# Eight layer norms of a two-block transformer kernel: sums that stand inside the last tile's products, an earlier root table, the variance ahead of the subtractions

## The chip, the cores and the metric

One core of a Trainium2 chip. The metric is device time in microseconds, from the start to the end of one execution, as the median over the runs shown. TensorE (PE in the rows) makes the matrix products, VectorE (DVE) and ScalarE (ACT) the elementwise work, GpSimd (POOL) little here, SyncE (SP) issues the loads of weights.

## The reference, cut to what matters

Two layers of a first block (state space scan, differential attention and attention to a memory side by side, merged, projected, normed) are followed by two layers of a second block (feed-forward, a mixer of convolution and attention, feed-forward, each followed by a norm). There are eight layer norms: one in each layer of the first block, three in each layer of the second. All of it is float32.

```python
def _layernorm(t, g, b):                       # first block; layer_norm of the second block is the same
    tf = t.astype(jnp.float32)
    mu = jnp.mean(tf, axis=-1, keepdims=True)
    var = jnp.mean(jnp.square(tf - mu), axis=-1, keepdims=True)
    return (tf - mu) * lax.rsqrt(var + NORM_EPS) * g.astype(jnp.float32) + b.astype(jnp.float32)
...
        out = jnp.einsum('bsd,de->bse', merged, w_out[layer])
        x = _layernorm(DEEPNORM_ALPHA * x.astype(jnp.float32) + out, ln_g[layer], ln_b[layer]).astype(x.dtype)
...
        h = layer_norm(ALPHA * h + 0.5 * swiglu(h, ffn1_w_up[l], ffn1_w_down[l]), ln_g[l, 0], ln_b[l, 0])
        h = layer_norm(ALPHA * h + mix, ln_g[l, 1], ln_b[l, 1])
        h = layer_norm(ALPHA * h + 0.5 * swiglu(h, ffn2_w_up[l], ffn2_w_down[l]), ln_g[l, 2], ln_b[l, 2])
```

## The kernel before, in words

**Layout.** Activations stand transposed: `xT` holds 8 tiles (`KT`) of 128 features by 272 tokens (16 meta tokens and 256; the first block, and what follows the last mixer, use 256). A layer norm therefore sums over partitions, which TensorE does with a matrix of constants.

**Products.** Each float32 operand is split into a rounded high part and a low rest, and a product is three matmuls (`passes`, lines 582 to 584). An output tile of 8 features blocks is 24 matmuls (`proj`), an output tile of the feed-forward's down product 66 in three parts (`u` = 0, 1, 2 with 8, 8 and 6 blocks; tiles `o` = 0 and 1 alternate, so the last part of the last tile is 18 matmuls).

**Weights.** SyncE loads units of 256 columns into two slots of `raw` (a third one in some places). Each unit is two parts of 128 columns. ScalarE makes the high half of a part (`w_hi`, helper line 1086), VectorE the low half (`w_lo`, line 1576; both are called `split`), and only when both parts of a unit are through may SyncE load the next unit into that slot. Four parts are held at a time. All engines run their instructions in the order in which the code is written and wait on semaphores.

**A layer norm.** The work is spread over three engines. `sum_tile` (VectorE, lines 1657 and 1659) adds an output tile to `xT`, which also frees its PSUM bank. After the first four tiles, `sum_first` and `mean_tiles` make a provisional mean, and `centre` takes it off. `first_squares` and `square` (ScalarE) square the tiles. `sum_squares` (VectorE, lines 1684 to 1691) adds up tiles 4 and 5 and the squares of tiles 0 to 5. Then TensorE, in `last_sums` behind all products, makes six sums of two passes each: `off_first` (628) and `square_first` (633) for what was added up, `off_part` (638) and `square_part` (645) for tile 6, the same two for tile 7, and then 30 products on idle data (`keep_warm`, 652). `off_first` with its parts gives the rest of the mean, the other one the mean square.

`layer_norm` goes on from there. ScalarE squares the offset (`off2`); VectorE takes the offset off tiles 0 and 1 (`less_offset(0)`, 1698), makes the variance (1712), takes the offset off tiles 2 and 3; ScalarE takes the root meanwhile; VectorE inverts it (`reciprocal`, 1715), and then, tile by tile, scales (`scaled`, 1701), ScalarE adds the bias and makes `x_hi` (1083), VectorE makes `x_lo` (`lower`, 1706). The low half of the last part of weights (`last_split`) is VectorE's last work of the norm. TensorE starts the next stage with `first_three` (611, 613, 616), three output tiles at once, as the tiles of `x_hi` and `x_lo` come.

The root needs another table in ScalarE than Tanh or Exp; `root_table` takes a root of one column so that the table is there in time. In the first block the root's table is there already.

**Three kinds of norm.** Two follow `project_out` of the first block, two follow `project_out` of the mixer (`M5`), four follow the down product of a feed-forward (the last one is `final`: no split, no `first_three`, the output is turned and stored). In `project_out` the order on VectorE is, for tiles `o` = 4 to 7: `sum_tile`, for `o` = 6 `sum_squares`, then the split of part `o` + 4; on ScalarE: split of part `o` + 4, and from `o` = 5 on the square of tile `o` - 1. Parts 8 to 11 belong to the next stage.

## Time and profile before

| | us |
|---|---|
| median of 3 runs | 2460.07 |
| lowest and highest | 2457.79, 2460.84 |
| span of the profiled execution (first to last instruction) | 2461.1 |
| TensorE busy in it | 2406.2 (98%) |
| VectorE busy in it | 1719.8 (70%) |
| ScalarE busy in it | 1341.3 (54%) |

The only time of the profiled execution that is shown is its span; it lies 1.0 above the median and 0.3 above the highest run. Three views are read: the chain of waits (the work that ended last, followed back, in order of time), the timeline of one engine, and the list of who waited for whom. In a timeline a row starts with the start time and the duration; "x2" is a run of two that overlap; the bracket says how long the engine sat idle and for whom.

### The profile page before, as it was taken

The page shows a single profiled execution, that of the slowest core. Times are in us where ns is not written, and L with a number is a line of the kernel's source. Part 1 is how long each engine was busy: PE and PEld are TensorE (multiplying, and loading weights), DVE is VectorE, ACT ScalarE, POOL GpSimd, SP SyncE. Part 2 cuts the span into 40 slices and gives each one's busy share as a digit, 9 for nine tenths or more (in the row PEclk, how much of TensorE's full clock was granted, in tenths as well). Part 3 has the DMA queues.
Part 4 walks back from the last instruction along what each step waited for, and adds up shares of the span by engine and source line. Part 5 has one row for each costly group of instructions (what it writes and reads, how often), then busy time and mean ns, then how long its engine had stood idle before and what let it go on. Part 6 is the DMA issues. An engine that isn't in the chain of part 4 may idle for free.

```text
span 2461.1 us, 48297 instructions
## 1 busy us (share of the span) xinstructions
PE 2406.2 (98%) x18906; PEld 2303.5 (94%) x18906; DVE 1719.8 (70%) x2565; ACT 1341.3 (54%) x2355; POOL 90.3 (4%) x101
## 2 busy tenths in 40 slices
PE   9999999999999999999999999999999999999998
PEld 8899999999899999999999997899999999789998
DVE  7888677776888867786766566676566656668665
ACT  6788655544688855563444445454444444555443
POOL 0000000000100000000100010010001001001000
PEclk9999999999899999999999999999999999999999
DMA  7444444455344444445455554345545554434553
GB/s 215 141 151 124 152 155 147 145 171 188 103 148 144 135 141 154 138 145 193 141 172 179 168 153 122 106 141 183 167 159 171 171 171 145 132 109 153 189 179 112
DMA packets 397977, 376.08 MB, mean 153 GB/s; under 512 B 27200, under 2 KB 396014, under 8 KB 397694
## 3 DMA queue, kind: packets, MB, share of 16 engines
q1 hardware_dynamic: 397821, 373.94, 48.2%
q8 instruction: 107, 1.75, 0.3%
q14 instruction: 49, 0.39, 0.1%
HBM read 372.84 MB, written 1.05 MB: 152 GB/s over the span
## 4 chain that ended last, share of the span: by engine, by line
PE 78%; DVE 13%; ACT 3%; DVEq 3%; DMA 2%; issue 1%; SPq 0%; ACTq 0%
PE ps L582 22%; PE ps L584 21%; PE ps L583 21%; DVE scratch L1799 3%; DVE w_lo L1576 2%; DVEq L1798 2%; PE ps L804 2%; PE ps L835 1%; PE ps L836 1%; PE ps L837 1%; ACT w_hi L1086 1%; ACT scratch L1086 1%; DVE xT L1701 1%; DMA raw<-in_ffn_w_up 1%; DVE xT L1698 1%
## 5 line engine op out<-in xcount | busy, mean ns | idle before, releaser
L1576 DVE TENSOR_TENSOR w_lo<-raw,w_hi 128x1024 fp32r<-128x1024 f32 x664 | 812.4, 1229 | 421.2 <-ACT w_hi L1086 419.6
L582 PE MATMUL ps<-x_hi,w_hi 128*128 128x256 f32 (+1 forms) x3664 | 1057.6, 289 | 8.7 <-DVE scratch L2018 3.7
L583 PE MATMUL ps<-x_lo,w_hi 128*128 128x256 f32 (+1 forms) x3664 | 1044.4, 285 | 0.0
L584 PE MATMUL ps<-x_hi,w_lo 128*128 128x256 f32 (+1 forms) x3664 | 1041.4, 284 | 0.0
L1086 ACT ACTIVATE w_hi<-raw 128x1024 fp32r<-128x1024 f32 x664 | 697.9, 1056 | 441.5 <-PE ps L584 358.0
L582 PEld LDWEIGHTS ps<-x_hi,w_hi 128*128 128x128 f32 x3664 | 692.7, 189 | 34.6 <-issue 26.9
L583 PEld LDWEIGHTS ps<-x_lo,w_hi 128*128 128x128 f32 x3664 | 693.8, 189 | 2.0
L584 PEld LDWEIGHTS ps<-x_hi,w_lo 128*128 128x128 f32 x3664 | 695.4, 190 | 0.0
L582 PE MATMUL ps<-big_r,w_hi 128*128 128x272 f32 (+1 forms) x832 | 238.9, 287 | 0.0
L584 PE MATMUL ps<-big_r,w_lo 128*128 128x272 f32 (+1 forms) x832 | 238.1, 286 | 0.0
L1086 ACT ACTIVATE scratch<-ps 128x256 f32<-128x256 f32 (+9 forms) x328 | 122.6, 385 | 172.0 <-PE ps L837 77.4
L583 PE MATMUL ps<-gates_r,w_hi 128*128 128x272 f32 (+1 forms) x704 | 201.3, 286 | 0.0
L583 PE MATMUL ps<-big_r,w_hi 128*128 128x256 f32 (+1 forms) x640 | 180.1, 281 | 0.0
L1083 ACT ACTIVATE scratch<-ps 128x256 f32<-128x256 f32 (+2 forms) x168 | 66.7, 400 | 175.0 <-PE ps L584 160.0
L584 PEld LDWEIGHTS ps<-big_r,w_lo 128*128 128x128 f32 x832 | 156.6, 188 | 0.0
L582 PEld LDWEIGHTS ps<-big_r,w_hi 128*128 128x128 f32 x832 | 156.3, 188 | 0.2
L582 PE MATMUL ps<-scratch_r,w_hi 128*128 128x256 f32 x512 | 145.1, 283 | 2.6 <-DVE scratch L1985 2.6
L584 PE MATMUL ps<-scratch_r,w_lo 128*128 128x256 f32 x512 | 144.9, 283 | 0.0
L583 PEld LDWEIGHTS ps<-gates_r,w_hi 128*128 128x128 f32 x704 | 132.5, 188 | 0.1
L583 PEld LDWEIGHTS ps<-big_r,w_hi 128*128 128x128 f32 x640 | 121.5, 190 | 0.1
L526 POOL TENSOR_TENSOR xT<-xT,norm_bias 128x272 f32<-128x272 f32 (+1 forms) x56 | 52.0, 962 | 1709.4 <-DVE x_lo L1706 1709.4
L1799 DVE SCALAR_TENSOR_TENSOR scratch<-scratch,pa_all 128x256 f32<-128x256 f32 x192 | 93.6, 487 | 23.3 <-ACT scratch L1083 12.0
(304 smaller groups left out, 3095.4 us busy)
## 6 DMA issues: line engine op xcount, KB each, us to landing
raw<-in_w_in SPq DMA_DIRECT2D x184, 512.0 KB, 4.7
raw<-in_ffn_w_up SPq DMA_DIRECT2D x176, 512.0 KB, 4.4
raw<-in_ffn_w_down SPq DMA_DIRECT2D x64, 512.0 KB, 4.3
raw<-in_mix_w_in SPq DMA_DIRECT2D x64, 512.0 KB, 4.6
scratch<-in_w_in SPq DMA_DIRECT2D x40, 512.0 KB, 4.8
raw<-in_w_mem_kv SPq DMA_DIRECT2D x32, 512.0 KB, 4.6
raw<-in_w_br_ssd SPq DMA_DIRECT2D x32, 512.0 KB, 4.1
raw<-in_ffn_w_down SPq DMA_DIRECT2D x32, 384.0 KB, 3.7
```

The source lines that it names most:

```text
L526: m = pool.tensor_tensor(x, x, norm_bias[:, o:o + 1].to_broadcast([P, n]), ALU.add)
L582: mm(out, wh, xh, start=first, stop=False)
L583: mm(out, wh, xl, start=False, stop=False)
L584: return mm(out, wl, xh, start=False, stop=last)
L804: m = mm(b[e * 64:(e + 1) * 64, q], x_dt[:, 2 * d + t, j * 64:(j + 1) * 64], decay[:, j % 4, w], start=(n == 0), stop=(n == 3), skip_group ...
L835: mm(out, xh, wh, start=(j == 0), stop=False)
L836: mm(out, xh, wl, start=False, stop=False)
L1083: return act.activation(out, in_, f, **kw)
L1086: return act.activation(out, in_, ACT.Copy, scale=scale)
L1576: tt(w_lo[:, p % PARTS, :, :], raw_at(slot_of(Q, p))[:, :, (p % 2) * P:(p % 2 + 1) * P], wh_f[:, p % PARTS, :, :], ALU.subtract).then_inc( ...
L1798: v.drain()
L1799: m = stt(c, conv_in[:, j, n:n + SEQ], tap(n), c, ALU.mult, ALU.add)
```

## The change

Four edits. (1) `last_sums` loses four of its six sums: a new `early_sums` makes `off_first`, `square_first` and the two sums of tile 6 inside the last output tile, after 5 of 8 blocks in `project_out`, after 3 of the last 6 in the down product. (2) For that, in `project_out`, ScalarE squares tiles 4 and 5 both in step 5 and VectorE does `sum_squares` at the end of step 5, not in step 6. (3) `root_table` moves: in `project_out` from behind step 6 to step 4, ahead of the split of step 5; in the feed-forward from behind the last split to step 18 of 24. (4) In `layer_norm` VectorE makes the variance first and takes the offset off tiles 0 and 1 behind it, off tiles 2 and 3 only after the reciprocal; after it the order is two `scaled`, one `less_offset`, two `lower`, with a `drain` ahead of each further pair.

```diff
-            def proj(Q, T, k, p, x, n=SEQ, j0=0, nk=KT, own=None):
+            def proj(Q, T, k, p, x, n=SEQ, j0=0, nk=KT, own=None, between=None):
...
                 for j in range(j0, j0 + nk):
+                    if between and j == 5:
+                        between()
...
-            def last_sums(T, NL, n):
-
+            def early_sums(T, NL, n):
+
+                off_first(NL, n)
+                square_first(NL, n)
                 off_part(T, 6, n)
                 square_part(NL, 6, n)
+
+            def last_sums(T, NL, n):
+
                 off_part(T, 7, n)
                 square_part(NL, 7, n)
                 keep_warm(WARM)
...
-                        proj(Q, T, o, o, x, n)
+                        proj(Q, T, o, o, x, n, between=(lambda: early_sums(T, NL, n)) if o == KT - 1 else None)
...
+                                if p == 4 * 6 - 1 and j == 3:
+                                    early_sums(T + FT, NL, size)
...
                     if o == 4:
                         first_squares(NL + 1, row + (PC_LNB + KT), pc_, size)
-                    if o >= 5:
-                        square(LH + M5_H, o - 1, size)
-                root_table()
+                        root_table()
+                    if o == 5:
+                        square(LH + M5_H, 4, size)
+                        square(LH + M5_H, 5, size)
...
                     if r == 18:
                         square(T + FT, 4, size)
                         square(T + FT, 5, size)
+                        root_table()
...
                 v.wait_ge(S["off_squared"], NL + 1)
-                less_offset(0)
                 v.wait_ge(S["var_done"], NL + 1)
                 tt(rstd[:, 0:n], ps[3][:, 0:n], off2[:, 0:n], ALU.subtract).then_inc(S["var_ready"], 1)
-                less_offset(2)
+                less_offset(0)
                 v.wait_ge(S["rstd_ready"], NL + 1)
                 v.reciprocal(rstd[:, 0:n], rstd_in[:, 0:n])
                 v.drain()
                 if final:
+                    less_offset(2)
+                    v.drain()
                     for o in range(4):
                         scaled(o)
...
-                scaled(0)
-                scaled(1)
-                less_offset(4)
-                lower(0)
-                scaled(2)
...
+                for o in (0, 2, 4, 6):
+                    if o:
+                        v.drain()
+                    scaled(o)
+                    scaled(o + 1)
+                    if o < 6:
+                        less_offset(o + 2)
+                    lower(o)
+                    lower(o + 1)
                 last_split()
...
                     if o == SUB - 1:
                         sum_first(NL + 1, size)
-                    if o == 6:
-                        sum_squares(NL + 1, size)
                     if o < KT - 1:
                         split(L + M5_Q, o + 4)
+                    if o == 5:
+                        sum_squares(NL + 1, size)
```

**TensorE at the end of the first feed-forward**, before, from the last matmul of the products on (`big_r`, `gates_r` are the hidden activations, `scratch` holds sums and squares, `const` the constants):

```order
L582 MATMUL ps<-big_r,w_hi 128x272
L583 MATMUL ps<-gates_r,w_hi 128x272
L584 MATMUL ps<-big_r,w_lo 128x272
L628 MATMUL ps<-scratch,const 128x272 [waits off_summed]
L633 MATMUL ps<-scratch,const 128x272 [waits sq_summed]
L638 MATMUL ps<-xT,const 128x272 [waits bank_free0]
L645 MATMUL ps<-scratch,const 128x272 [waits sq_ready]
L638 MATMUL ps<-xT,const 128x272 [waits bank_free1]
L645 MATMUL ps<-scratch,const 128x272 [waits sq_ready]
L652 MATMUL ps<-mem_hi 128x256 x30
```

And now, from three matmuls ahead of the sums on (of the nine matmuls behind them the first three and the last three):

```order
L584 MATMUL ps<-big_r,w_lo 128x272
L630 MATMUL ps<-scratch,const 128x272 [waits off_summed]
L635 MATMUL ps<-scratch,const 128x272 [waits sq_summed]
L640 MATMUL ps<-xT,const 128x272 [waits bank_free0]
L647 MATMUL ps<-scratch,const 128x272 [waits sq_ready]
L582 MATMUL ps<-big_r,w_hi 128x272
...
L584 MATMUL ps<-big_r,w_lo 128x272
L640 MATMUL ps<-xT,const 128x272 [waits bank_free1]
L647 MATMUL ps<-scratch,const 128x272 [waits sq_ready]
L654 MATMUL ps<-mem_hi 128x256 x30
```

Four sums moved ahead of nine matmuls of the last tile; the sum that waits for the last tile's bank (bank_free1) now stands directly behind the matmul that ends this tile.

**VectorE in the same norm**, before, from the sum of the last tile on:

```order
L1659 TENSOR_TENSOR xT<-xT,ps 128x272 [waits tile_done]
L1698 TENSOR_TENSOR xT<-xT,ps 128x544 [waits off_squared]
L1712 TENSOR_TENSOR scratch<-ps,scratch 128x272 [waits var_done]
L1698 TENSOR_TENSOR xT<-xT,ps 128x544
L1715 RECIPROCAL scratch<-scratch 128x272 [waits rstd_ready]
L1701 SCALAR_TENSOR_TENSOR xT<-xT,pc_all,scratch 128x272 x2
L1698 TENSOR_TENSOR xT<-xT,ps 128x544
L1706 SCALAR_TENSOR_TENSOR x_lo<-xT,pc_all,x_hi 128x272 [waits x_hi_ready]
L1701 SCALAR_TENSOR_TENSOR xT<-xT,pc_all,scratch 128x272
L1706 SCALAR_TENSOR_TENSOR x_lo<-xT,pc_all,x_hi 128x272 [waits x_hi_ready]
```

And now, in the same place:

```order
L1666 TENSOR_TENSOR xT<-xT,ps 128x272 [waits tile_done]
L1718 TENSOR_TENSOR scratch<-ps,scratch 128x272 [waits var_done,off_squared]
L1705 TENSOR_TENSOR xT<-xT,ps 128x544
L1721 RECIPROCAL scratch<-scratch 128x272 [waits rstd_ready]
L1708 SCALAR_TENSOR_TENSOR xT<-xT,pc_all,scratch 128x272 x2
L1705 TENSOR_TENSOR xT<-xT,ps 128x544
L1713 SCALAR_TENSOR_TENSOR x_lo<-xT,pc_all,x_hi 128x272 [waits x_hi_ready] x2
L1708 SCALAR_TENSOR_TENSOR xT<-xT,pc_all,scratch 128x272 x2
L1705 TENSOR_TENSOR xT<-xT,ps 128x544
L1713 SCALAR_TENSOR_TENSOR x_lo<-xT,pc_all,x_hi 128x272 [waits x_hi_ready] x2
```

Ahead of the reciprocal two subtractions and the variance became the variance and one subtraction; behind it three subtractions stand instead of two (drains have no row here).

**ScalarE in the mixer's `project_out`**, before, from step 4 on:

```order
L1083 ACTIVATE scratch<-xT 128x544 [waits centred] x2
L1086 ACTIVATE w_hi<-raw 128x1024 [waits tile_done]
L1083 ACTIVATE scratch<-xT 128x272 [waits bank_free0]
L1086 ACTIVATE w_hi<-raw 128x1024 [waits weights_in1,tile_done]
L1083 ACTIVATE scratch<-xT 128x272 [waits bank_free1]
L1083 ACT_TABLE_LOAD
L1083 ACTIVATE stats<-const 128x1
L1083 ACTIVATE scratch<-xT 128x272 [waits bank_free0]
```

And now:

```order
L1088 ACTIVATE scratch<-xT 128x544 [waits centred] x2
L1088 ACT_TABLE_LOAD
L1088 ACTIVATE stats<-const 128x1
L1091 ACTIVATE w_hi<-raw 128x1024 [waits tile_done]
L1088 ACTIVATE scratch<-xT 128x272 [waits bank_free0]
L1088 ACTIVATE scratch<-xT 128x272 [waits bank_free1]
L1091 ACTIVATE w_hi<-raw 128x1024 [waits weights_in1,tile_done]
L1088 ACTIVATE scratch<-xT 128x272 [waits bank_free0]
```

The load of the table moved ahead of the split of step 5, and the square of tile 5 ahead of the split of step 6. SyncE's rows are the same in both kernels.

## Rows read from the trace of the kernel before

**Rows 1.** The page: the span, and the engines' busy time and share.

```profile
span 2461.1 us, 48297 instructions
PE 2406.2 (98%) x18906; PEld 2303.5 (94%) x18906; DVE 1719.8 (70%) x2565; ACT 1341.3 (54%) x2355; POOL 90.3 (4%) x101
```

**Rows 2.** Chain of waits, end of the first feed-forward: start, duration, what.

```profile
1420.41 0.46 PE ps L628 x2
...
1422.24 0.47 PE ps L638 x2
...
1422.74 0.41 ACT scratch L1083
...
1423.17 0.72 DVE xT L1698
1423.89 0.35 DVE scratch L1712
...
1424.87 1.82 DVE scratch L1715
...
1434.99 1.15 DVE w_lo L1576
...
1436.85 5.81 DMA raw<-in_mix_w_in
```

**Rows 3.** Timeline of VectorE in the same norm.

```profile
1420.77 0.43 DVE L1659 TENSOR_TENSOR xT<-xT,ps 128x272 f32<-128x272 f32 x1
...
1426.77 0.91 DVE L1701 SCALAR_TENSOR_TENSOR xT<-xT,pc_all,scratch 128x272 f32<-128x272 f32 x2
1427.60 0.71 DVE L1698 TENSOR_TENSOR xT<-xT,ps 128x544 f32<-128x544 f32 x1
1428.23 0.50 DVE L1706 SCALAR_TENSOR_TENSOR x_lo<-xT,pc_all,x_hi 128x272 fp32r<-128x272 f32 x1
...
1434.49 0.50 DVE L1706 SCALAR_TENSOR_TENSOR x_lo<-xT,pc_all,x_hi 128x272 fp32r<-128x272 f32 x1 [0.18 <-ACT x_hi L1083]
```

**Rows 4.** Timeline of VectorE, two adds with a drain between (1198 us).

```profile
1198.54 0.69 DVE L1665 TENSOR_TENSOR scratch<-xT 128x512 f32<-128x512 f32 x1
1199.31 0.42 DVE L1667 TENSOR_TENSOR scratch<-scratch 128x256 f32<-128x256 f32 x1
```

**Rows 5.** TensorE's waits, whole span: line, for whom, total us, times, longest.

```profile
PE ps L611 <- ACT x_hi L1083: 8.0, 7, 1.2
...
PE ps L582 <- DVE scratch L2018: 3.7, 4, 2.1
...
PE ps L582 <- ACT scratch L1086: 2.3, 2, 1.4
```

**Rows 6.** Timeline of ScalarE in the first mixer's `project_out`.

```profile
1621.71 1.05 ACT L1086 ACTIVATE w_hi<-raw 128x1024 fp32r<-128x1024 f32 x1
...
1626.41 1.28 ACT L1083 ACT_TABLE_LOAD   x1
1627.71 0.20 ACT L1083 ACTIVATE stats<-const 128x1 f32<-128x1 f32 x1
1627.82 0.41 ACT L1083 ACTIVATE scratch<-xT 128x272 f32<-128x272 f32 x1
```

**Rows 7.** Timeline of VectorE in the same stage: tile 6, first and last add.

```profile
1625.01 0.44 DVE L1659 TENSOR_TENSOR xT<-xT,ps 128x272 f32<-128x272 f32 x1 [0.75 <-PE ps L584]
...
1627.49 0.44 DVE L1691 TENSOR_TENSOR scratch<-scratch 128x272 f32<-128x272 f32 x1
```

**Rows 8.** Timeline of TensorE in the same stage, end of the products.

```profile
1627.82 0.62 PE L628 MATMUL ps<-scratch,const 128*128 128x272 f32 x2
...
1629.65 0.62 PE L638 MATMUL ps<-xT,const 128*128 128x272 f32 x2
```

**Rows 9.** Stretches (columns: busy us and count by engine, PE's granted clock, DMA).

```profile
1232.70:1234.90 2.20, 0.12 (x1) 0.13 (x2) 1.04 (x3) 2.20 (x4) 0.00 (x0) 1.00 1.04 361
1236.30:1239.50 3.20, 3.20 (x16) 3.20 (x16) 2.54 (x3) 0.96 (x2) 0.00 (x0) 0.50 0.24 50
```

More of the change, by code:

```diff
@@ L1400, in _ @@
                         first_squares(l, l * PB_ROWS + PB_LNB, pb_, SEQ)
-                    if o >= 5:
-                        square(LH + D_H, o - 1, SEQ)
-                root_table()
+                        root_table()
+                    if o == 5:
+                        square(LH + D_H, 4, SEQ)
+                        square(LH + D_H, 5, SEQ)
                 for o in (6, 7):
@@ L1531, in _ @@
                         first_squares(NL + 1, row + (PC_LNB + KT), pc_, size)
-                    if o >= 5:
-                        square(LH + M5_H, o - 1, size)
-                root_table()
+                        root_table()
+                    if o == 5:
+                        square(LH + M5_H, 4, size)
+                        square(LH + M5_H, 5, size)
                 for o in (6, 7):
@@ L1725, in layer_norm @@
                     return
-                scaled(0)
-                scaled(1)
-                less_offset(4)
-                lower(0)
-                scaled(2)
-                lower(1)
-                scaled(3)
-                lower(2)
-                less_offset(6)
-                scaled(4)
-                lower(3)
-                scaled(5)
-                lower(4)
-                scaled(6)
-                lower(5)
-                scaled(7)
-                lower(6)
-                lower(7)
+                for o in (0, 2, 4, 6):
[7 more added lines that the diff above has]
+                    lower(o + 1)
                 last_split()
@@ L2002, in _ @@
                         sum_first(l, SEQ)
-                    if o == 6:
-                        sum_squares(l, SEQ)
                     for p in ((), (4,), (5, 6), (7,), (8,), (9,), (10,), ())[o]:
                         split(L + D_Q, p)
+                    if o == 5:
+                        sum_squares(l, SEQ)
                 layer_norm(l, l * PB_ROWS + PB_LNG, l * PB_ROWS + PB_LNB, pb_, SEQ, lambda: split(L + D_Q, KT + 3))
@@ L2179, in _ @@
                         sum_first(NL + 1, size)
[L2180 to L2181 removed]
                     if o < KT - 1:
                         split(L + M5_Q, o + 4)
+                    if o == 5:
+                        sum_squares(NL + 1, size)
                 layer_norm(NL + 1, row + (PC_LNG + KT), row + (PC_LNB + KT), pc_, size, lambda: split(L + M5_Q, KT + 3))
```

6 lines of the change are left out of this document (removed).

## The prediction

> **What bounds the kernel now.** The page comes first: TensorE is busy for 98% of the span [rows 1], so whatever lengthens its queue lengthens the time, and what can be won lies in its waits. The list of its waits says where these are: the start of `first_three` waits for ScalarE's `x_hi` in all seven norms that have one, 8.0 us together, 1.2 at most; a little later TensorE waits again, for what ScalarE and VectorE make of the next weights (2.1 us the longest, 3.7 and 2.3 in sum) [rows 5]. Then the chain of waits at the end of the first feed-forward [rows 2]. It is to be read in three stretches. From 1420.41 to 1422.71 TensorE makes five pairs of sums back to back, 0.46 each (the first and the last are shown). From 1422.74 the chain alternates between ScalarE and VectorE until the reciprocal at 1424.87. From there VectorE alone carries it to the low half of the last part of weights (1434.99), which frees a slot of `raw`; the load that follows takes 5.81. So a norm has two ends: the start of `first_three`, which TensorE waits for, and the last split, which the next weights wait for. The second one is on the chain in the six norms in the middle: TensorE's later wait ends with work on the unit that was loaded last. After the first norm the weights are not late, and in the last one nothing is loaded.
>
> **The sums inside the last tile.** The four moved pairs cost TensorE as much as before, 4 x 0.46 = 1.84 in a norm of 272 tokens. They used to hide something, though: while TensorE made them, VectorE added the last tile (1420.77, 0.43) [rows 3] and ScalarE squared it. Now the sum that needs this tile stands directly behind its last product. In the new order the last product, whose end stands before the chain's first pair at 1420.41, ends at 1420.41 + 1.84 = 1422.25; 0.02 later VectorE adds it (0.43), 0.04 later TensorE starts the sum of tile 7: 1422.74. Such a pair lasts 0.62 from its own start [rows 8], so it ends at 1423.36, not at 1422.71: **+0.65** in each of the four feed-forwards. TensorE would have to stand idle inside the last tile for the move to gain, and the five pairs of the chain [rows 2] and the products ahead of them run without a gap.
>
> **The variance first.** Before, the offset's square ended at 1423.14; then VectorE needed 0.72 and 0.35 until the root could start, and the reciprocal began at 1424.87 [rows 2]. Now only the variance stands there. It needs the last pair of sums, 0.46 behind the 1422.71 at which the offset's pair ends, so it begins at 1423.20. From its start to the reciprocal it took 0.98 (1423.89 to 1424.87); I add 0.06, because it can no longer start while the instruction ahead of it ends. The reciprocal begins at 1424.24, and the subtraction that now lies beside the root ends before it. **-0.63** in each norm.
>
> **Behind the reciprocal.** One `less_offset` more: 0.63, the step from its start at 1427.60 to the next instruction at 1428.23 [rows 3]. And three drains. Two independent instructions overlap: two `scaled` last 0.91 together [rows 3], so the second starts 0.08 before the first one ends. With a drain between, the add at 1198.54 ends at 1199.23 and the next one starts at 1199.31, 0.08 after [rows 4]. A drain costs 0.16 to 0.17, three 0.50. The wait for `x_hi` at the end (0.18 at 1434.49 [rows 3]) moves to tile 6 and stays. **+1.13** from the reciprocal to the last split. The bounds of the drains are 0 and 0.50; I take 0.50, since rows 4 are this very case.
>
> Page against row: the Trainium skill (VectorE: DVE Perf Modes, The DRAIN you can't avoid) says that after every VectorE instruction the next one does not start until the pipe is empty. By that an explicit drain would cost nothing. Rows 3 speak against it, and another section of the same page lets an instruction that is not held start earlier.
>
> `first_three` starts with tile 0 as before, but it takes a tile in about 1.13, and the pairs come late for it: a pair of tiles takes VectorE two `scaled`, one subtraction, two `lower` and a drain, 0.91 + 0.63 + 0.91 and a little, about 2.4 against TensorE's 2.26. I count about 0.45 of small waits there (bounds 0 and 1.0). In the six middle norms they lie in front of the later wait for weights, which covers them; they count in the first norm.
>
> **`project_out`.** Here VectorE's adding-up has to be done before TensorE reaches the sums inside tile 7. In the mixer, ScalarE's split of step 5 starts at 1621.71, behind the two squares. Now a table load of 1.28 and the probe stand ahead of it, 1.41 from 1626.41 to 1627.82 [rows 6], and the load cannot overlap the squares (0.12): it starts at 1623.24 and ends at 1624.30. VectorE's half then lasts until 1625.55. `sum_squares` took 2.48, from the end of the add at 1625.01 + 0.44 to 1627.49 + 0.44 [rows 7], so it ends at 1628.03. TensorE reaches the second of the moved pairs nine matmuls of 0.125 before 1627.82 plus one pair of 0.46, at 1627.15 [rows 8]. **It waits 0.92.** The add of tile 6 follows at once (until 1628.4) and is in time for the third pair. The last product then ends 0.92 later than by the sum above, and the sum of tile 7 starts at 1631.25 instead of 1629.65 [rows 8]: **+1.60**. Bounds: 0.65, if ScalarE and VectorE get ahead of what I count, and 1.60. I take the upper one, since each term has a row. In the first block the root's table is there already, so the load falls away: between 0 and 0.9 of wait, I take 0.3, which makes +0.9 in the second norm. In the first one TensorE waited anyway for the added squares, which stood behind a late load; that goes, and I set the sum at +0.5 there.
>
> Page against row: the Trainium skill (ScalarE: Activation LUTs, What ACT_TABLE_LOAD costs) puts a switch of tables at about 1283 ns for the load and 1380 ns for a drain, 2.66 us. The load agrees with the 1.28 of rows 6. The drain does not show: the next instruction starts 0.02 after the load. With the page's total the mixer's two norms would lose 1.38 more each, 2.8 us together.
>
> In the feed-forward the load moves to step 18, where ScalarE idles between splits; the square of tile 6 stands directly behind the last split and is there about 0.5 before TensorE asks for it. Nothing is queued there that TensorE needs soon: 0.
>
> **The sum**, at the point that ends each norm's stage:
> - three feed-forwards: 0.65 - 0.63 + 1.13 = 1.15 each, 3.5
> - two mixers: 1.60 - 0.63 + 1.13 = 2.10 each, 4.2
> - second norm: 0.9 - 0.63 + 1.13 = 1.4
> - first norm, by `first_three`: 0.5 - 0.6 + 0.6 = 0.5
> - last norm: 0.65 - 0.63 + one subtraction (0.63) and a drain (0.16) ahead of everything that follows = 0.8
>
> Together **+10.4 us**. The span of the profiled execution, 2461.1, becomes 2471.5; it lies 1.0 above the median of the runs, so the median goes from 2460.07 to **2470.5**.
>
> **The rivals.**
> - *The drains cost nothing.* The sum loses 6 x 0.50 + 0.16 = 3.2: 2467. For it speaks that some of them follow a wait on `x_hi`; against it rows 4. 0.05.
> - *The clock.* After the second norm TensorE had stood for 2.1 us (1232.70 to 1234.90, busy for 0.12 of 2.20), and soon after its granted clock is 0.50, 1.2 GHz, from 1236.30 on [rows 9]. By the sums above this wait grows by about 0.7, as do the waits in the other five stages, of which the longest is 1.4 [rows 5]. Each further stretch as long as that of rows 9 (3.2) costs about 1.6. One to three of them: 2472 to 2475, 2477 with four. For the forecast without any speaks that waits of 1.4 left the clock alone. 0.13.
> - *The delay of the last split is taken up*, because another condition ends TensorE's later wait. Then only what reaches `first_three` counts: the same sum without 6 x 1.13 and with small waits of 0.2 on average is 10.4 - 6.8 + 1.2 = 4.8; without any waits 3.6. 2464 to 2465, on the border. Against it speaks the chain, which goes through this split and its load [rows 2]. 0.12.
> - *Not slower: the moved sums are free.* If TensorE has gaps inside the last tile (a wait for the part of weights that it uses there), the four pairs fall into them, and what follows comes up to 1.84 earlier in each of eight norms, 14.7 together: 10.4 - 14.7 = -4.3, 2456. It decides from a gap of 1.3 per norm on (10.4 by 8), at which the sum turns negative. The rows show such a gap nowhere; in the mixer the sums bring a wait of their own. 0.08.
>
> That the change doesn't do what it says is hardly possible: the order of the instructions shows all four edits.
>
> **How the numbers follow.** Forecast 0.60 (2466 to 2474). 0.2% is 4.9 us, about what a measurement of this kernel can tell from no change; the border to slower is 2465.0. Slower: 0.60 + 0.05 + 0.13 and a quarter of the third rival, 0.03: 0.81. Within: the rest of the third, 0.09, and 0.05 of the fourth: 0.14. Faster: 0.03 of the fourth and 0.02 for what I don't see: 0.05. The range is 2463.5 to 2477.5: its lower end takes in free drains together with mixers that do not wait (10.4 - 3.2 - 1.9 = 5.3) and the upper part of the third rival, the upper end four stretches at half clock. Below it lie the fourth rival, what I don't see and a little of the third, 0.13, above it 0.03.
>
> **What would show it.** In the profile of the changed kernel, per norm: TensorE idle for about 0.5 to 0.65 ahead of the sum of tile 7, for VectorE's add; in the two mixers a wait of about 0.9 at the second of the moved sums, for `sum_squares`; from the end of the offset's sum to the reciprocal 1.53 instead of 2.16; from the reciprocal's end to the last split's start about 9.4 instead of 8.2; the load behind it equally later, and TensorE's wait before the next weights 0.5 to 0.8 longer. I am wrong if TensorE doesn't wait for the last tile, if the last split comes no later than before behind the last product, or if TensorE's later waits don't grow.

## The result: 0.4% slower, and where the profile shows it

| | us | runs |
|---|---|---|
| before, median (lowest, highest) | 2460.07 (2456.82, 2461.77) | 5 |
| changed, median (lowest, highest) | 2467.90 (2467.12, 2475.52) | 5 |
| ratio, with its 95% interval | 1.0038 (1.0027 to 1.0049) | |

The change costs 7.8 us by the medians, about 9.3 by the ratio. Measured once more on another occasion (below) the ratio was again 1.0038 (1.0025 to 1.0052), the difference of the medians 8.8. The forecast was 2470.5; the time lies within its range. The profiled execution of the changed kernel took 2467.90 with a span of 2466.1, so 1.8 us of a run lie outside the span; the profiled execution of before, with its span of 2461.1, was then, by an estimate, one of some 2463, slower than its median.

The page of the changed kernel [rows 1 are those of before]:

```profile
span 2466.1 us, 48328 instructions
PE 2409.0 (98%) x18906; PEld 2301.6 (93%) x18906; DVE 1721.7 (70%) x2565; ACT 1337.7 (54%) x2355; POOL 91.3 (4%) x101
```

TensorE at the end of the first feed-forward, its timeline (the chain of the same place before is rows 2):

```profile
1416.52 0.62 PE L630 MATMUL ps<-scratch,const 128*128 128x272 f32 x2
...
1417.89 0.62 PE L647 MATMUL ps<-scratch,const 128*128 128x272 f32 x2
...
1420.16 0.73 PE L640 MATMUL ps<-xT,const 128*128 128x272 f32 x2 [0.53 <-DVE xT L1666]
1420.72 0.62 PE L647 MATMUL ps<-scratch,const 128*128 128x272 f32 x2
1420.98 3.94 PE L654 MATMUL ps<-mem_hi 128*128 128x256 f32 x30
1425.63 0.62 PE L613 MATMUL ps<-x_hi,w_hi 128*128 128x272 f32 x3 [0.70 <-ACT x_hi L1088]
```

The four moved pairs follow each other without a gap, and then the sum of tile 7 waits 0.53 for VectorE's add of that tile. This wait did not exist before. VectorE in the same norm [answers rows 3]:

```profile
1419.67 0.44 DVE L1666 TENSOR_TENSOR xT<-xT,ps 128x272 f32<-128x272 f32 x1 [1.69 <-PE ps L584]
1421.45 0.44 DVE L1718 TENSOR_TENSOR scratch<-ps,scratch 128x272 f32<-128x272 f32 x1 [1.35 <-PE ps L647]
1421.81 0.71 DVE L1705 TENSOR_TENSOR xT<-xT,ps 128x544 f32<-128x544 f32 x1
1422.49 1.85 DVE L1721 RECIPROCAL scratch<-scratch 128x272 f32<-128x272 f32 x1
...
1425.89 0.91 DVE L1713 SCALAR_TENSOR_TENSOR x_lo<-xT,pc_all,x_hi 128x272 fp32r<-128x272 f32 x2
1426.89 0.91 DVE L1708 SCALAR_TENSOR_TENSOR xT<-xT,pc_all,scratch 128x272 f32<-128x272 f32 x2
...
1433.75 1.22 DVE L1583 TENSOR_TENSOR w_lo<-raw,w_hi 128x1024 fp32r<-128x1024 f32 x1
```

From the start of the variance to the reciprocal it is 1.04. From the reciprocal's start to the last split's it is 11.26 (1422.49 to 1433.75); before it was 10.08:

```profile
1424.83 1.85 DVE L1715 RECIPROCAL scratch<-scratch 128x272 f32<-128x272 f32 x1
...
1434.91 1.22 DVE L1576 TENSOR_TENSOR w_lo<-raw,w_hi 128x1024 fp32r<-128x1024 f32 x1
```

TensorE's waits over the whole span (line, for whom, total, times, longest), the answer to rows 5:

```profile
PE ps L582 <- DVE scratch L2017: 5.0, 4, 1.9
PE ps L613 <- ACT x_hi L1088: 4.4, 7, 0.7
PE ps L640 <- DVE xT L1666: 4.2, 8, 0.5
...
PE ps L635 <- DVE scratch L1698: 1.9, 3, 0.9
...
PE ps L582 <- ACT scratch L1091: 1.2, 2, 0.7
```

Two waits are new: eight times 0.51 to 0.53 for the last tile (L640), and up to 0.9 at the second moved sum (L635). Of the later waits for the next weights, the one that VectorE ends (L582, L2017) grew from 3.7 to 5.0, the one that ScalarE ends (L582, L1091) fell from 2.3 to 1.2. (L2017 makes no weights: it is the feed-forward's step that frees TensorE's bank, and on VectorE it comes late behind the split of the load.) The wait of `first_three` fell from 8.0 to 4.4, but that is no gain: the idle products in front of it only end later (at 1424.92 in the rows above), and from the reciprocal to `first_three` it is 3.14 in both kernels. In the first mixer's `project_out`, ScalarE, VectorE and TensorE [answers rows 6 to 8]:

```profile
1620.21 1.28 ACT L1088 ACT_TABLE_LOAD   x1
1621.50 0.20 ACT L1088 ACTIVATE stats<-const 128x1 f32<-128x1 f32 x1
1621.61 1.04 ACT L1091 ACTIVATE w_hi<-raw 128x1024 fp32r<-128x1024 f32 x1
```

```profile
1622.69 1.23 DVE L1583 TENSOR_TENSOR w_lo<-raw,w_hi 128x1024 fp32r<-128x1024 f32 x1 [1.18 <-ACT w_hi L1091]
...
1625.96 0.44 DVE L1698 TENSOR_TENSOR scratch<-scratch 128x272 f32<-128x272 f32 x1
```

```profile
1626.45 0.73 PE L635 MATMUL ps<-scratch,const 128*128 128x272 f32 x2 [0.76 <-DVE scratch L1698]
```

The table load holds the split back, the split holds VectorE (idle for 1.18), `sum_squares` ends late, TensorE waits 0.76.

The best common clock of the two traces are the eight reciprocals. The table shows by how much the stage from one reciprocal to the next became longer than in the profile of before, for the stages from norm 3 on; ahead of it, stretches at half the clock blur the comparison (point 5 below). "Sums", "norm" and "split late" are experiments 1, 2 and 8.

| stage | forecast | changed | sums | norm | split late |
|---|---|---|---|---|---|
| norm 3 to 4 (mixer) | 2.1 | 2.01 | 1.50 | -0.09 | 0.38 |
| 4 to 5 | 1.15 | 1.23 | 0.51 | 0.32 | 1.25 |
| 5 to 6 | 1.15 | 1.30 | 0.70 | 0.67 | 1.52 |
| 6 to 7 (mixer) | 2.1 | 0.78 | 4.03 | -1.11 | 1.71 |
| 7 to 8 | 1.15 | 1.31 | 0.74 | 0.53 | 1.37 |
| 8 to the end | 0.8 | 0.75 | 0.00 | 0.76 | 0.23 |

(In the stage from 6 to 7, "sums" and "split late" hold a stretch at half clock that the others don't: 3.4 us at 1.2 GHz, so worth 1.7 at most.) A second profile of the changed kernel (experiment 9) has 1.55, 1.17, 1.42, 0.73, 1.41 and 0.76 in these stages: two profiles of one kernel differ by up to 0.46 in a stage.

### The profile page after: what moved, and what is told of

Same layout as the page of the kernel before. It is cut to its first block, busy times and chain, and to the rows that moved or that the text cites. A ratio compares the mean times of both kernels' runs of the same rounds, so it can differ in the third digit from the quotient of the medians.

```text
span 2466.1 us, 48328 instructions
## 1 busy us (share of the span) xinstructions
PE 2409.0 (98%) x18906; PEld 2301.6 (93%) x18906; DVE 1721.7 (70%) x2565; ACT 1337.7 (54%) x2355; POOL 91.3 (4%) x101
## 4 chain that ended last, share of the span: by engine, by line
PE 75%; DVE 13%; ACT 4%; DVEq 3%; DMA 2%; issue 1%; SPq 1%; ACTq 0%
PE ps L582 21%; PE ps L584 20%; PE ps L583 20%; DVE scratch L1798 4%; DVE w_lo L1583 3%; DVEq L1797 2%; PE ps L811 2%; ACT w_hi L1091 1%; PE ps L842 1%; PE ps L843 1%; PE ps L844 1%; DMA raw<-in_ffn_w_up 1%; ACT scratch L1091 1%; DVE xT L1708 1%; DVE xT L1705 1%
## 5 line engine op out<-in xcount | busy, mean ns | idle before, releaser
L582 PE MATMUL ps<-x_hi,w_hi 128*128 128x256 f32 (+1 forms) x3664 | 1056.4, 288 | 9.5 <-DVE scratch L2017 5.0
L1091 ACT ACTIVATE w_hi<-raw 128x1024 fp32r<-128x1024 f32 x664 | 697.1, 1055 | 432.0 <-PE ps L584 351.8
L582 PEld LDWEIGHTS ps<-x_hi,w_hi 128*128 128x128 f32 x3664 | 690.7, 189 | 35.8 <-issue 28.6
L582 PE MATMUL ps<-big_r,w_hi 128*128 128x272 f32 (+1 forms) x832 | 239.7, 288 | 0.0
L1091 ACT ACTIVATE scratch<-ps 128x256 f32<-128x256 f32 (+9 forms) x328 | 122.5, 385 | 169.2 <-PE ps L844 77.4
L582 PEld LDWEIGHTS ps<-big_r,w_hi 128*128 128x128 f32 x832 | 156.4, 188 | 0.3
L582 PE MATMUL ps<-scratch_r,w_hi 128*128 128x256 f32 x512 | 145.1, 283 | 2.7 <-DVE scratch L1984 2.7
```

Of the source, the lines that this page charges most:

```text
L582: mm(out, wh, xh, start=first, stop=False)
L1091: return act.activation(out, in_, ACT.Copy, scale=scale)
```

## The experiments

"Before" was run beside the kernels of each group: 2460.36, 2459.88 and 2461.28 us for the first four, the next four and the last three.

**1. The moved sums alone.** The changed kernel, with VectorE's order of the norm as before (behind the reciprocal too, which the diff leaves out).

```diff
                 v.wait_ge(S["off_squared"], NL + 1)
+                less_offset(0)
                 v.wait_ge(S["var_done"], NL + 1)
...
-                less_offset(0)
+                less_offset(2)
```

> The change with the layer norm's order on VectorE put back as it was: the early sums, the earlier squares and the earlier table alone. Theory of the prediction: the sum of tile 7 waits for VectorE's add in every norm (0.65 each in four feed-forwards), the second of the moved sums waits in the mixers (0.8 to 0.9 more), nothing is won: 4 x 0.65 + 2 x 1.6 + 0.9 = 6.7 slower than before, 2466 to 2467. Rival (the moved sums are nearly free and the new order on VectorE makes all the loss): within 2 us of before.

Measured: 2468.65, ratio 1.0033 (1.0021 to 1.0044), 8.3 us more where 6.7 was expected. The moved sums alone make nearly all of the loss. TensorE at the end of the feed-forward in the second layer:

```profile
1837.47 0.72 PE L640 MATMUL ps<-xT,const 128*128 128x272 f32 x2 [0.53 <-DVE xT L1666]
1838.04 0.63 PE L647 MATMUL ps<-scratch,const 128*128 128x272 f32 x2
```

From the end of the last product to the reciprocal it is 3.39 here and 4.42 before (in the norms of 272 tokens, as in what follows; in those of 256 it is about 0.1 less); the four pairs that left this stretch take 1.84, so 0.81 of it was added.

**2. The order of the norm alone.** The kernel before, with the changed kernel's VectorE order in `layer_norm` (behind the reciprocal too).

```diff
-                less_offset(0)
                 v.wait_ge(S["var_done"], NL + 1)
...
-                less_offset(2)
+                less_offset(0)
```

> Only the layer norm's order on VectorE is changed (variance first, the third subtraction and the drains behind the reciprocal); sums, squares and table stand as before. Theory: the start of first_three comes 0.6 earlier, but the last split 1.13 - 0.63 = 0.5 later, and the load behind it too: 6 x 0.5 and little in the first and last norm, 3 to 4 slower, 2463 to 2464. Rival (what counts is the start of first_three): 0.6 earlier in each of eight norms, 4 to 5 faster, 2455.

Measured: 2462.42, ratio 1.0003 (0.9994 to 1.0012): no difference that can be told. Theory (3 to 4 slower) and rival (4 to 5 faster) both failed. Ahead of the reciprocal 0.53 is won (3.89 instead of 4.42 from the last product), behind it the last split is 1.18 later. The stages of the table say where this counts: plus 0.3 to 0.7 between norms that load weights of a feed-forward, nothing or less than nothing where the mixer's weights are loaded.

**3. The last split early, in the changed kernel.** ScalarE makes its half between the squares of tiles 6 and 7, VectorE directly behind the add of tile 7, so that the load behind it starts 13 us sooner.

```diff
-                for o in (6, 7):
-                    square(LH + M5_H, o, size)
-                layer_norm(NL + 1, 0, size, lambda: split(L + M5_Q, KT + 3))
+                square(LH + M5_H, 6, size)
+                split_after(L + M5_Q, LH + M5_H, 7, KT + 3)
+                square(LH + M5_H, 7, size)
+                layer_norm(NL + 1, 0, size, None)
...
-                last_split()
```

> The changed kernel, but the last part of weights is split behind the last tile's products instead of behind the norm: ScalarE between the squares of tiles 6 and 7, VectorE between the add of tile 7 and the variance. Theory: the load behind it is issued about 10 us earlier and TensorE's later waits for weights (1.9, 0.7, 1.0, 0.9, 0.5 and 1.2 in the trace of the changed kernel, 6.2 together) go; ScalarE's square of tile 7 comes 1.05 later, which costs up to 0.6 of it in each norm: 3 to 6 faster than the changed kernel, about 2463. Rival (those waits end with something else than this load): no gain, 2468 or slower by the delayed square.

Measured: 2470.31, ratio 1.0037 (1.0023 to 1.0050): no gain, the expectation failed. The trace shows what is late instead, at the end of the mixer's `project_out` (ScalarE, VectorE, TensorE):

```profile
1629.39 1.06 ACT L1091 ACTIVATE w_hi<-raw 128x1024 fp32r<-128x1024 f32 x1 [2.05 <-PE ps L584]
1630.36 0.41 ACT L1088 ACTIVATE scratch<-xT 128x272 f32<-128x272 f32 x1
```

```profile
1630.48 1.23 DVE L1587 TENSOR_TENSOR w_lo<-raw,w_hi 128x1024 fp32r<-128x1024 f32 x1 [0.65 <-ACT w_hi L1091]
1631.66 0.44 DVE L1722 TENSOR_TENSOR scratch<-ps,scratch 128x272 f32<-128x272 f32 x1
```

```profile
1630.83 0.72 PE L647 MATMUL ps<-scratch,const 128*128 128x272 f32 x2 [0.21 <-ACT scratch L1088]
```

The split stands on both engines in the stretch that the six sums used to cover: the square of tile 7 is late by 0.21, the variance waits for the split's end, and the reciprocal starts 3.33 behind the last product instead of 2.86. What the load won, the norm lost: TensorE's waits from 12 to 30 us behind the seven reciprocals with a next stage come to 7.7 in the changed kernel and 5.2 here, and the norm lost 0.47 to 0.49 in each of the seven.

**4. The sums back.** The kernel before with the early split of experiment 3, the norm's order of experiment 2 and, in the feed-forward, the root's table at step 18; the six sums stand behind the products, and `project_out` has its squares, its `sum_squares` and its table where they were.

> All six sums behind the products as before, with the variance first and the last split early (ScalarE between the squares of tiles 6 and 7, VectorE behind the add of tile 7); in the feed-forward the table is loaded early as in the change. Theory: the sums hide the add, both squares and the split; the reciprocal comes 0.6 earlier than before, and TensorE's later waits for weights (2.1, 0.9, 0.6, 0.3, 1.4, 0.6, 5.9 together) go: 6 to 9 faster than before, 2451 to 2454. Rival (the waits have another cause, or the split delays the variance): not faster than before by more than 3.

Measured: 2455.24, ratio 0.9982 (0.9973 to 0.9991), faster than both kernels. The reciprocal starts 3.89 behind the last product, exactly as in experiment 2: with 2.3 us of sums beside it the split costs nothing. The gain is 5.1, less than the 6 to 9 expected: of TensorE's waits from 12 to 30 us behind the reciprocals, 7.3 before, 3.3 are left.

**5. The table load later.** The changed kernel with the mixer's `root_table` behind the split of step 6.

```diff
                     if o == 4:
                         first_squares(NL + 1, row + (PC_LNB + KT), pc_, size)
-                        root_table()
                     if o == 5:
                         square(LH + M5_H, 4, size)
                         square(LH + M5_H, 5, size)
+                    if o == 6:
+                        root_table()
```

> The changed kernel with one edit: in the mixer's project_out the load of the root's table stands behind ScalarE's split of step 6, no longer ahead of the split of step 5. Theory (the load ahead of the split delays VectorE's sum_squares, and TensorE waits for it inside tile 7): the two waits of 0.8 and 0.9 at the second moved sum (L635 for VectorE's scratch) go, so does about as much of the time: 1.3 to 1.7 less than the changed kernel, 2466.2 to 2466.6. Rival (the load only moves the wait, since the square of tile 6 now stands behind it and its sum is asked for inside tile 7): the waits at L635 go, one of 0.5 to 1 for ScalarE at the sum of tile 6's squares comes, and the time stays at 2467.5 to 2468.

Measured: 2466.16, ratio 1.0028 (1.0018 to 1.0038), as the theory said. The medians alone would not tell 1.7 us, but the trace does: the waits of 0.76 and 0.94 at L635 are gone in both mixers (one of 0.7 is left at L635, in the first block), and none for ScalarE came in their place. The stage from 3 to 4 lasts 0.93 less than in the changed kernel and 6 to 7 lasts 1.00 less, 0.47 and 0.95 less than in its second profile.

**6. The split early, alone.** The kernel before with the edit of experiment 3 and nothing else.

> The kernel before with one edit: the last part of weights is split directly behind the last tile (ScalarE between the squares of tiles 6 and 7, VectorE behind the add of tile 7), not at the norm's end. Theory (the six sums behind the last product cover this split, which they could not in the changed kernel, where it delayed the square of tile 7 and the variance): the reciprocal still starts about 4.4 behind the last product, the load behind the split is done long before TensorE asks for it, and of the later waits of 2.1, 0.5+0.9, 0.6, 0.3, 0.5+1.4 and 0.6 us about 5 us go: 2454.5 to 2456.5. Rival (the gain of the kernel with the sums back came from the norm's new order, and the split costs half a microsecond a norm wherever it stands): 2459 to 2460.5.

Measured: 2457.45, ratio 0.9989 (0.9980 to 0.9998). The reciprocal starts 4.42 to 4.46 behind the last product, as in the kernel before, so the cover holds. The gain of 2.4 is half of what the theory expected and lies between its numbers and the rival's. The trace says where the other half went: TensorE's waits from 12 to 30 us behind the reciprocals fell from 7.3 to 4.5 only, and 3.9 of these are new, more than 22 us behind the reciprocal, where the next load is now the late one. The longest, behind norm 7, where that load took 6.02:

```profile
2269.08 0.58 PE L582 MATMUL ps<-x_hi,w_hi 128*128 128x256 f32 x1 [2.36 <-DVE scratch L2018]
```

**7. Two pairs back as cover.** The changed kernel with the sums of tile 6 behind the last product again.

```diff
                 square_first(NL, n)
-                off_part(T, 6, n)
-                square_part(NL, 6, n)
 
             def last_sums(T, NL, n):
 
+                off_part(T, 6, n)
+                square_part(NL, 6, n)
```

> The changed kernel with one edit: the two sums of tile 6 stand behind the last product again; the sums of what was added up stay inside the last tile. Theory (what the moved sums cost is the loss of cover for VectorE's add and ScalarE's square of the last tile): the pair of sums, 0.92, covers the add again, TensorE's eight waits of 0.5 for the last tile (L640 for xT) go, and the reciprocal comes 0.5 to 0.75 earlier in each of eight norms: 4 to 6 less than the changed kernel, 2462 to 2464. Rival (the moved sums cost by their number, because they break up the products, or because VectorE has to add up the squares earlier): the waits of 0.5 stay or the time comes back by half at most where they go, 2465.5 to 2468.

Measured: 2463.38, ratio 1.0015 (1.0006 to 1.0024). The wait for the last tile is gone; the end of the first feed-forward of layer 2 on TensorE:

```profile
1834.83 0.62 PE L640 MATMUL ps<-xT,const 128*128 128x272 f32 x2
1835.28 0.62 PE L647 MATMUL ps<-scratch,const 128*128 128x272 f32 x2
1835.74 0.62 PE L640 MATMUL ps<-xT,const 128*128 128x272 f32 x2
```

The reciprocal starts 2.98 behind the last product, 2.06 without the two pairs' 0.92; in the changed kernel it is 2.86. That is 0.80 less in each of eight norms, 6.4; by the ratios 5.7 came back, by the medians 4.3 to 5.3. It is also what experiment 2 has without its 1.84 of sums (3.89 - 1.84 = 2.05), where none had moved. So all of the 0.81 of experiment 1 is lost cover: two of the four pairs can move without it, apart from the mixers' wait for `sum_squares`, which stays; the other two can't.

**8. The last split late, alone.** The kernel before; VectorE's half of the last split is made twice at each norm's end.

```diff
                 v.wait_ge(hi_ready, 4 * Q + p + 1)
+                if twice:
+                    tt(w_lo[:, p % PARTS, :, :], raw_at(slot_of(Q, p))[:, :, (p % 2) * P:(p % 2 + 1) * P], wh_f[:, p % PARTS, :, :],
+                       ALU.subtract)
+                    v.drain()
```

> The kernel before with VectorE's half of the last split made twice at the end of every norm (one more subtraction and a drain, about 1.2), and nothing else: the last split ends 1.2 later, TensorE's start of first_three is not touched. Theory (the load behind this split ends TensorE's later wait): its later wait grows by about 1.2 where the weights of a feed-forward are loaded (norms 4, 5 and 7), and by less where the load is stretched by other transfers (norms 2, 3 and 6): 3.6 plus 0.5 to 3, 2464.5 to 2467. Rival (the delay is taken up by another condition, and what the norm's new order costs behind the reciprocal is the pace of first_three alone): 2460 to 2461.

Measured: 2465.38, ratio 1.0023 (1.0014 to 1.0033), 5.5 us more. VectorE at norm 5, and TensorE's later wait there (0.34 in the kernel before, 18.9 behind the reciprocal; now 20.6 behind it):

```profile
1851.30 1.22 DVE L1577 TENSOR_TENSOR w_lo<-raw,w_hi 128x1024 fp32r<-128x1024 f32 x1
1852.59 1.51 DVE L1580 TENSOR_TENSOR w_lo<-raw,w_hi 128x1024 fp32r<-128x1024 f32 x1
```

```profile
1861.79 0.39 PE L582 MATMUL ps<-x_hi,w_hi 128*128 128x272 f32 x1 [1.36 <-DVE scratch L2022]
```

The second subtraction lasts 1.51, so the split ends 1.58 later, not 1.2. Counted from the reciprocal, the later wait ends 1.2, 1.6 and 1.5 later at norms 4, 5 and 7, but only 0.4 and 0.2 later at norms 3 and 6, and 0.7 earlier at norm 2. There the load took less time when it started later (why, the last section says). The load behind the last split of norm 6, on the chain of waits of before, of the changed kernel and of this one:

```profile
2060.21 6.26 DMA raw<-in_mix_w_in
```

```profile
2063.59 4.77 DMA raw<-in_mix_w_in
```

```profile
2064.13 4.87 DMA raw<-in_mix_w_in
```

At norm 2 it was 6.66, 5.29 and 4.45, while at norm 5 it was 4.43, 4.39 and 4.48.

**9. The changed kernel again**, for the differences of 1 to 3 us.

> The changed kernel once more, beside the next two on the same chip, because differences of 1 to 3 us between it and its variants are read: 2467 to 2469 by every theory; under 2465 the differences read so far would be put in doubt.

Measured: 2470.08, ratio 1.0038 (1.0025 to 1.0052). That is 1.1 above the expected range, but the kernel before was at 2461.28 beside it, 1.2 above its first median; the ratio is the same.

**10. Two subtractions ahead of the reciprocal, no drains.**

```diff
                 less_offset(0)
+                less_offset(2)
                 v.wait_ge(S["rstd_ready"], NL + 1)
...
                 for o in (0, 2, 4, 6):
-                    if o:
-                        v.drain()
                     scaled(o)
                     scaled(o + 1)
-                    if o < 6:
-                        less_offset(o + 2)
+                    if o < 4:
+                        less_offset(o + 4)
```

> The changed kernel with the offset taken off tiles 2 and 3 ahead of the reciprocal again (behind the variance and the first subtraction), and with no drains behind it, so that two subtractions stand there as before the change. Theory (a drain costs 0.16 to 0.17, the third subtraction 0.63, and the last split's end counts in the norms that load weights of a feed-forward): the reciprocal starts about 0.6 later behind the last product, 3.4 to 3.5 instead of 2.86, the last split starts about 10.1 behind it instead of 11.26 and so 0.5 earlier in sum, and about 0.5 goes in three to six norms: 2465 to 2466.5. Rival (drains cost nothing, since VectorE empties its pipe after every instruction anyway): only the subtraction moves, 0.6 is lost ahead of the reciprocal and 0.6 won behind it, 2467.5 to 2468.5.

Measured: 2471.82, ratio 1.0041 (1.0027 to 1.0054): no gain. It lies above both ranges; against the changed kernel beside it (2470.08) it is no difference that can be told, as the rival said, but not for its reason. Of this kernel's VectorE, norm 4:

```profile
1637.84 0.91 DVE L1713 SCALAR_TENSOR_TENSOR x_lo<-xT,pc_all,x_hi 128x272 fp32r<-128x272 f32 x2
1638.67 0.91 DVE L1708 SCALAR_TENSOR_TENSOR xT<-xT,pc_all,scratch 128x272 f32<-128x272 f32 x2
...
1642.04 0.92 DVE L1713 SCALAR_TENSOR_TENSOR x_lo<-xT,pc_all,x_hi 128x272 fp32r<-128x272 f32 x2 [0.18 <-ACT x_hi L1088]
...
1643.96 0.92 DVE L1713 SCALAR_TENSOR_TENSOR x_lo<-xT,pc_all,x_hi 128x272 fp32r<-128x272 f32 x2 [0.18 <-ACT x_hi L1088]
```

Without a drain `scaled` starts 0.08 before `lower` ends (1638.67 against 1637.84 + 0.91); with one it starts 0.09 after it (1425.89 + 0.91 against 1426.89, above). A drain does cost 0.17. But a wait of 0.18 for `x_hi` now stands in the third pair as well, in time that a drain used to fill, so the stretch to the last split shrinks by 0.92 (10.34 instead of 11.26) and not by 1.13. The reciprocal comes 0.58 later (3.44 instead of 2.86). The net 0.3 is then taken back in part: the loads at norms 2, 3 and 6 are longer again (6.8, 6.6 and 6.2 from the split's end to ScalarE's next split, against 6.2, 5.7 and 5.5), with a transfer of instructions in each of the three (last section). Whether this kernel is really a little slower than the changed one the intervals can't say.

**11. Experiment 4 with the norm's old order.**

> The kernel with the sums back behind the products and the last split directly behind the last tile, but with VectorE's order of the norm as before the change (two subtractions, the variance between them, no drains). Theory (with the split out of the way the new order wins 0.53 ahead of the reciprocal and loses 0.49 in the pace of first_three, and what remains is the last norm's 0.7 and small waits): within 1.5 of the kernel with the new order, 2454 to 2457. Rival (the new order itself is what made that kernel the fastest, by about 0.5 in each of eight norms): 2458.5 to 2460.

Measured: 2456.40, ratio 0.9981 (0.9972 to 0.9990), the same as experiment 4's 0.9982. Out of the way of the last split, the new order wins 0.53 ahead of the reciprocal and gives it back in `first_three`, from whose start to the next product it is 9.67 instead of 9.18.

## Why the prediction was right

1. **The sums inside the last tile: right, the term too small.** The wait for the last tile is there as described (0.51 to 0.53 at L640, eight times), and experiment 7 shows that it is cover and nothing else that was lost. The term was +0.65 and measured +0.81: the step took 0.49 for the wait and 0.62 for a pair of sums, but the wait is 0.53 and the pair that starts after it takes 0.73.

2. **The variance first: right, 0.53 instead of 0.63** (experiment 2). From the offset's sum to the reciprocal it is 1.6, as forecast 1.53 with the end of the second pair 0.08 later than counted.

3. **Behind the reciprocal: the delay was right, what it costs was not in three norms.** The last split stands 1.18 later, forecast 1.13. The sum charged this in full in six norms. In norms 4, 5 and 7 it arrives: the later wait ends 1.0, 1.1 and 1.1 later behind the reciprocal. In norms 2, 3 and 6 it ends 0.2 earlier, 0.4 later and 0.3 earlier (in the second profile of the changed kernel 0.95, 0.09 and 0.40 earlier). This is the step that failed: it took the load behind the split as fixed (rows 2: 5.81) and moved it as a whole. Experiment 8 shows the same with the delay alone. The third rival (the delay is taken up) was thus true for half of the norms, though by a shorter load: in the profile of before a transfer of instructions lay inside the load at these three norms, in the changed kernel it lay at the load's start or outside (last section). By the prediction's own sign it was wrong there: these waits did not grow but fell, from 2.13, 0.94 and 1.40 to 1.90, 0.74 and 0.50, while those at norms 4, 5 and 7 grew from 0.63, 0.34 and 0.62 to 1.02, 0.90 and 1.17.

4. **`project_out`: right.** Forecast wait 0.92, measured 0.76 and 0.94 in the two mixers and 0.2 in the second norm (forecast 0.3); experiment 5 takes it away in the mixers and wins 1.4 to 1.9 by the two stages. In the last norm the forecast was +0.8, the trace has 0.75 behind the reciprocal. The Trainium skill (ScalarE: Activation LUTs, What ACT_TABLE_LOAD costs) adds a drain of 1380 ns to the load; after the load's 1.28 at 1620.21 the next instruction starts at 1621.50, so the trace does not show it here either.

5. **The clock: the rival fell.** After the second norm TensorE stood for 1.9, and its granted clock stayed at 1.00, 2.4 GHz, where before it had gone to 0.50 [rows 9]. Nor does the wait alone decide it: in experiment 1 TensorE stood for 2.12 in the same place, and the clock stayed too. Columns as in rows 9, changed kernel:

```profile
1234.90:1238.10 3.20, 3.20 (x26) 3.01 (x25) 2.83 (x4) 2.39 (x3) 0.00 (x0) 1.00 0.20 55
```

In the whole execution the granted clock was 0.996, against 0.992 in the profile of before, whose extra stretches at 1.2 GHz lie in the first block and around norm 2. Therefore the two spans differ by 5.0 only, the medians by 7.8 and, measured again, by 8.8. Over the executions of that second occasion the granted clock was 0.9936 on average in the changed kernel and 0.9935 in the kernel before, so no further stretches show there. One of the first five executions, 2475.52, had 0.992 where the other four had 0.995 or 0.996.

**The sum, put right.** Forecast 10.4. The terms ahead of the reciprocal were too small by 0.18 to 0.26 in seven norms, together +1.7 (in a feed-forward 0.28 instead of 0.02: 2.86 + 1.84 - 4.42). In the first norm there is no clean figure: its wait for the added squares, 0.78 in the profile of before, is 1.33 in experiment 8 and none in experiment 6. The load took 3.6 back in norms 2, 3 and 6 (forecast 3.4, measured -0.2). The wait for `sum_squares` and the delay in norms 4, 5 and 7: 0.2 less each. Together 8.1, against 7.8 and 8.8. That the forecast came this close is luck: two errors had opposite signs.

**Drains.** The Trainium skill (VectorE: DVE Perf Modes, The DRAIN you can't avoid) says that the next instruction does not start until the pipe is empty; by that an explicit drain would be free. The trace does not agree: one costs 0.17 (experiment 10). With the exception in the same section, for an instruction that is not held, the overlap of 0.08 agrees. But three of them are worth less than their sum, since a wait for ScalarE fills part of the gap. The rival "drains cost nothing" came close in its time (2467) and is wrong in its reason.

**What stays open.** Why the early split alone gained 2.4 and with the table's load moved to step 18 about 5 (experiments 6 and 11, whose intervals overlap, and whose later waits are 4.5 and 5.0); and what places the transfer of instructions that lengthens the load at norms 2, 3 and 6 (next section but one).

## What to carry to other kernels

Work that "does not need the last result" and stands behind it is not idle: it may be the cover under which other engines finish the last result. Before moving it ahead, take the time that those engines need from the end of the last product (here 0.53) and leave so much behind; two of the six pairs were not enough, four were. Moving the others wins nothing either, unless the engine has a gap to put them into. A delay on the path to a load counts in full only where the load's own duration is fixed: compare its length in several stages first, and look at what else is transferred while it runs.

## What the runs showed of the hardware

**A transfer of instructions lengthens a load.** Where the load behind the last split was long, its last microsecond moved almost nothing. Stretches of the kernel before at norm 6, in the middle of the load and ahead of its end (the last two columns are the share of the DMA engines and GB/s):

```profile
2062.50:2063.50 1.00, 1.00 (x10) 0.97 (x8) 1.00 (x1) 0.83 (x1) 1.00 (x2) 1.00 1.13 393
2064.60:2065.80 1.20, 1.20 (x12) 1.20 (x11) 1.04 (x1) 0.00 (x0) 1.20 (x1) 1.00 0.07 20
```

and of the changed kernel behind its load:

```profile
2068.00:2069.20 1.20, 1.20 (x12) 1.20 (x11) 0.42 (x1) 0.82 (x1) 1.20 (x2) 1.00 0.00 0
```

The share of 0.07 is about one engine of sixteen (an estimate: one sixteenth is 0.06): the others were done, and the load was not complete until the last one was. What goes with it is one transfer of 16 KB of instructions. The queues from a load's issue until 3.4 us later (packets, MB, share of sixteen engines), at norm 6 before and in the changed kernel, and at norm 5 before:

```profile
q1 hardware_dynamic: 815, 0.82, 81.1%
q8 instruction: 1, 0.02, 1.9%
```

```profile
q1 hardware_dynamic: 837, 0.84, 82.1%
```

```profile
q1 hardware_dynamic: 915, 0.92, 80.7%
```

These loads took 6.26, 4.77 and 4.43. The nine profiles with the last split at the norm's end have 54 loads behind it, at norms 2 to 7. In 14 of them a transfer of 16 KB of instructions starts 0.2 to 3.4 us behind the issue, and they take 5.0 to 6.7. In the other 40 it starts later (3.5 or more, as at norms 4 and 5 of before) or there is none, and they take 4.4 to 5.0. In the kernel before it starts 1.54, 1.09 and 2.94 behind the issue at norms 2, 3 and 6. In the six profiles with the split delayed by 1.1 or more it never starts between 0.4 and 3.5 there. What places it is not shown, and it moves from execution to execution: in the two profiles of the changed kernel it starts 0.30 and 3.94 behind the issue at norm 2, where the load takes 5.29 and 4.57. That it holds up the load's packets on the engine that it uses is an inference: at norm 6 it took 1.04 and a packet of the load 0.05 on average, but the trace doesn't name engines.

**The same kernel, other clocks.** Two executions of the changed kernel (the first profile, and experiment 9) at the start of the program:

```profile
8.00:12.00 4.00, 4.00 (x19) 3.82 (x18) 3.70 (x10) 2.54 (x5) 0.00 (x0) 1.00 1.07 379
```

```profile
8.00:12.00 4.00, 4.00 (x17) 3.40 (x16) 3.70 (x8) 3.18 (x5) 0.00 (x0) 0.57 1.07 374
```

The granted clock is 1.00 in one and 0.57 in the other, in a stretch that the change doesn't touch. A stretch at half clock that one profile has and another lacks is no effect of an edit until several executions agree.
